# The sample's projections on two to four column groups of TensorE

## What was changed

Matmuls of the sample that each had a bank of their own now go to different groups of 32 columns of TensorE, and so to partitions 0, 32, 64 and 96 of one bank, interleaved step by step over the contraction. The three tiles of a retention head share a bank, two value tiles do (in the second of each two slabs), u shares one with g, and an out-projection has four parts: its two halves of the columns, each with the even and the odd steps apart. ScalarE and VectorE read the tiles at the new partitions, and VectorE adds the even and the odd parts, two more operations of 16x512 for each layer. A sample projection waits for its bank ahead of its first matmul, no longer on it.

```diff
-            def sample_proj(i, w):
+            def sample_proj(i, tiles):
                 pt, free = take(('sp', i), next_bank('ring', RING))
+                need(free)
                 for k in range(8):
-                    ins = pe.matmul(pt[0:NS, :], XTs[:, k, :], w(k), start=(k == 0), stop=(k == 7))
-                    if k == 0:
-                        held(ins, free)
+                    for r, w in enumerate(tiles):
+                        ins = pe.matmul(pt[32 * r:32 * r + NS, :], XTs[:, k, :], w(k), start=(k == 0), stop=(k == 7))
                 ins.then_inc(sp_full, 1)
...
-                sample_proj(3 * h, lambda k: col[3 * h % 6][:, :, k, :])
-                sample_proj(3 * h + 1, lambda k: row8[(3 * h + 1) % 6][:, k, :])
-                sample_proj(3 * h + 2, lambda k: row8[(3 * h + 2) % 6][:, k, :])
+                sample_proj(h, (lambda k: col[3 * h % 6][:, :, k, :],
+                                lambda k: row8[(3 * h + 1) % 6][:, k, :],
+                                lambda k: row8[(3 * h + 2) % 6][:, k, :]))
...
-            def sample_out(i, src, s, banks):
-                pt, free = take(('sy', i), next_bank('ring', banks))
+            def sample_out(li, src, s, banks):
+                pt, free = take(('sy', li), next_bank('ring', banks))
+                need(free)
                 for t in range(16):
-                    ins = pe.matmul(pt[0:NS, :], src[:, t, :], row4[(s + t // 4) % 6][:, t % 4, i % 2 * 512:(i % 2 + 1) * 512],
-                                    start=(t == 0), stop=(t == 15))
-                    if t == 0:
-                        held(ins, free)
+                    for nh in range(2):
+                        r = 32 * (2 * nh + t % 2)
+                        ins = pe.matmul(pt[r:r + NS, :], src[:, t, :], row4[(s + t // 4) % 6][:, t % 4, nh * 512:(nh + 1) * 512],
+                                        start=(t < 2), stop=(t > 13))
                 ins.then_inc(sy_full, 1)
...
-                    if hf == 1:
-                        if s == 0:
-                            need((strn_dve, strn_no[('x', 0)] + 1))
-                        sample_proj(12 + s, lambda k: row8[sl % 6][:, k, :])
+                    if hf == 1 and s % 2 == 1:
+                        need((strn_dve, strn_no[('x', 0)] + 1))
+                        sample_proj(H + s // 2, (lambda k: row8[(sl - 1) % 6][:, k, :], lambda k: row8[sl % 6][:, k, :]))
...
+                    if t == 4:
+                        pt, free = take(('u',) + u, next_bank('ug', (0, 1, 2, 3)))
+                        take(('g',) + u, home[('u',) + u])
+                        need(free)
+                        if ugm[late] > 1:
+                            need((m_dve, ugm[late] - 1))
+                        for k in range(8):
+                            ins = pe.matmul(pt[0:NS, :], XTs[:, k, :], col[su % 6][:, :, k, :], start=(k == 0), stop=(k == 7))
+                            if k == 7:
+                                ins.then_inc(u_full, 1)
+                            ins = pe.matmul(pt[32:32 + NS, :], XTs[:, k, :], col[sgl % 6][:, :, k, :], start=(k == 0), stop=(k == 7))
+                        ins.then_inc(g_full, 1)
...
             def sample_residual(li):
...
                 for nh in range(2):
-                    dve.scalar_tensor_tensor(r, r, ALPHA, bank[home[('sy', i)]][0:NS, :], ALU.mult, ALU.add)._wait_ge(sy_full, i + 1).then_inc(sy_dve, 1)
+                    dve.scalar_tensor_tensor(half[nh], half[nh], ALPHA, part[2 * nh], ALU.mult, ALU.add)._wait_ge(sy_full, li + 1).then_inc(sy_dve, 1)
+                for nh in range(2):
+                    dve.tensor_tensor(half[nh], half[nh], part[2 * nh + 1], ALU.add)._wait_ge(sy_dve, 4 * li + nh + 1).then_inc(sy_dve, 1)
```

More of the change, by code:

```diff
@@ L340, in slab_free @@
             if k < 4:
-                return (sp_full, 13 + k) if hf else (v_full, 8 * k + 8)
+                return (sp_full, H + 1 + k // 2) if hf else (v_full, 8 * k + 8)
             if k < 12:
@@ L373, in bank_read @@
                 return strn_dve, strn_no[a] + 1
+            if k == 'sp':
+                return sp_act, 3 * a[0] + 3 if a[0] < H else 2 * a[0] + H + 2
             done = {'sg': sg_act, 'sc': sc_dve, 'kT': kd_act, 'pu': s_dve, 'su': ss_dve, 'po': on_act,
-                    'spos': sop_dve, 'sp': sp_act, 'sy': sy_dve, 'fl': fl_act, 'set': set_dve}[k]
-            return done, {'set': 8 * a[0] + 9, 'spos': 2 * a[0] + 2}.get(k, a[0] + 1)
+                    'spos': sop_dve, 'sy': sy_dve, 'fl': fl_act, 'set': set_dve}[k]
+            return done, {'set': 8 * a[0] + 9, 'spos': 2 * a[0] + 2, 'sy': 4 * a[0] + 4}.get(k, a[0] + 1)
         def tensor_program(pe):
@@ L610, in tensor_program @@
                     need((strn_dve, strn_no[('g', 3)] + 1))
-                    for i in range(2):
-                        sample_out(i, gTs, 12, RING + (PO,))
+                    sample_out(0, gTs, 12, RING + (PO,))
                 if tc == 11:
@@ L666, in tensor_program @@
                     su, sgl = 20 + 16 * hf + 2 * fg, 21 + 16 * hf + 2 * fg
-                    for kind, sl, full in (('u', su, u_full), ('g', sgl, g_full)):
+                    if t == 4:
[10 more added lines that the diff above has]
+                        ins.then_inc(g_full, 1)
+                    for kind, sl, full in (('u', su, u_full), ('g', sgl, g_full)) if t < 4 else ():
                         pt, free = take((kind,) + u, next_bank('ug', (0, 1, 2, 3)))
@@ L671, in tensor_program @@
                         for k in range(8):
[L672 to L675, removed]
+                            ins = pe.matmul(pt, col[sl % 6][:, t, k, :], XT[:, 2 * hf + bl, k, :], start=(k == 0), stop=(k == 7))
                             if k == 0:
@@ L693, in tensor_program @@
                         need((strn_dve, strn_no[('y', 3)] + 1))
-                        for i in range(2, 4):
-                            sample_out(i, yTs, 44, (0, 1, 2, 3))
+                        sample_out(1, yTs, 44, (0, 1, 2, 3))
                     for nh in range(2):
@@ L739, in sample_in @@
             def sample_in(h):
+                act.wait_ge(sp_full, h + 1)
                 for k in range(3):
-                    i = 3 * h + k
-                    act.wait_ge(sp_full, i + 1)
-                    src = bank[home[('sp', i)]][0:NS, :]
+                    src = bank[home[('sp', h)]][32 * k:32 * k + NS, :]
                     if k == 0:
@@ L829, in scalar_program @@
                         act.activation(gelu[i % 3][:], bank[home[('v', hf, s, j)]], AF.Gelu)._wait_ge(v_full, i + 1).then_inc(gv_act, 1)
-                    if hf == 1:
-                        act.wait_ge(sp_full, 13 + s)
-                        if s == 0:
+                    if hf == 1 and s % 2 == 1:
+                        act.wait_ge(sp_full, H + 1 + s // 2)
+                        if s == 1:
                             act.wait_ge(r_st[2], 16 * 6)
                             act.wait_ge(r_st[3], 16 * 6)
-                        act.activation(gvs[:, s * 512:(s + 1) * 512], bank[home[('sp', 12 + s)]][0:NS, :], AF.Gelu).then_inc(sp_act, 1)
+                        for i in range(2):
+                            act.activation(gvs[:, (s - 1 + i) * 512:(s + i) * 512], bank[home[('sp', H + s // 2)]][32 * i:32 * i + NS, :], AF.Gelu).then_inc(sp_act, 1)
                 for u in ugs:
@@ L853, in scalar_program @@
                         act.wait_ge(p_dve, q - 1)
-                    act.activation(tanh[q % 2][:np_, :], bank[home[('g',) + u]][:np_, :], AF.Tanh, scale=0.5)._wait_ge(g_full, q + 1).then_inc(th_act, 1)
+                    r = 0 if u[2] < 4 else 32
+                    act.activation(tanh[q % 2][:np_, :], bank[home[('g',) + u]][r:r + np_, :], AF.Tanh, scale=0.5)._wait_ge(g_full, q + 1).then_inc(th_act, 1)
             for i in range(4):
@@ L995, in sample_residual @@
             def sample_residual(li):
-                for nh in range(2):
[L997 to L1002, removed]
-                    dve.scalar_tensor_tensor(r, r, ALPHA, bank[home[('sy', i)]][0:NS, :], ALU.mult, ALU.add)._wait_ge(sy_full, i + 1).then_inc(sy_dve, 1)
-                dve.wait_ge(sy_dve, 2 * li + 2)
+                if li == 0:
+                    dve.wait_ge(xs_ld, 16)
+                else:
+                    dve.wait_ge(sxb_act, 1)
+                part = [bank[home[('sy', li)]][32 * i:32 * i + NS, :] for i in range(4)]
+                half = [Rs[:, nh * 512:(nh + 1) * 512] for nh in range(2)]
+                for nh in range(2):
+                    dve.scalar_tensor_tensor(half[nh], half[nh], ALPHA, part[2 * nh], ALU.mult, ALU.add)._wait_ge(sy_full, li + 1).then_inc(sy_dve, 1)
+                for nh in range(2):
+                    dve.tensor_tensor(half[nh], half[nh], part[2 * nh + 1], ALU.add)._wait_ge(sy_dve, 4 * li + nh + 1).then_inc(sy_dve, 1)
+                dve.wait_ge(sy_dve, 4 * li + 4)
```

(3 more changed lines are left out.)

## The computation

```python
def _retention_mixer(x, s0, pos, w_in, gn_gain, w_out):
    h = x @ w_in
    q, k, v, g = jnp.split(h, [RET_QKW, 2 * RET_QKW, 2 * RET_QKW + RET_VW], axis=-1)
    ...  # rotary on q and k, retention with state s0, per-head norm of o
    y = (jax.nn.silu(g) * o) @ w_out
    return y, s1

def _chunk_mlp_mixer(x, w_in, ln_g, ln_b, w_s, b_s, w_out):
    u, v, g = jnp.split(x @ w_in, 3, axis=-1)
    u = jax.nn.gelu(u, approximate=False)
    v = _layer_norm(jax.nn.gelu(v, approximate=False), ln_g, ln_b)
    mixed = ...  # causal mix of v within chunks of 128, plus b_s
    y = u * mixed * jax.nn.silu(g)
    return y @ w_out, v
```

## Baseline

| | |
|---|---|
| time, median of three runs | 1215.37 us (1215.14 to 1220.62) |
| the profiled execution's own time | 1211.39 us |
| its span on the slowest core | 1209.8 us |
| TensorE (PE) busy | 1119.5 us, 93% of the span |
| VectorE (DVE) busy | 753.2 us, 62% |
| ScalarE (ACT) busy | 446.9 us, 37% |
| GpSimd (POOL) busy | 529.0 us, 44% |
| the chain that ended last, by engine | PE 76%, DMA 8%, DVE 8%, issue 3% |
| mean granted TensorE clock, that core | 0.973 |

### One profiled run, no edit

How to read it: one execution, slowest core, us unless ns; L and a number is a source line. 1 busy time by engine, 2 the same in 40 slices (tenths; PEclk the granted TensorE clock), 3 DMA queues, 4 the chain that set the end, 5 groups by cost and what they waited for, 6 DMA issues and landing times.

```text
span 1209.8 us, 16616 instructions; the slowest of 8 cores (1200.4 to 1209.8 us)
## 1 busy us (share of the span) xinstructions
PE 1119.5 (93%) x5610; PEld 504.4 (42%) x5610; DVE 753.2 (62%) x1146; ACT 446.9 (37%) x651; POOL 529.0 (44%) x707
## 2 busy tenths in 40 slices
PE   4699998999899999968869989999999999999997
PEld 1244443444344434423324444444444444444443
DVE  1166656666666656748657856655567668555676
ACT  0256555655566555534212243333300333433200
POOL 4066656665666566634322211433332126333322
PEclk9899999999999999998989999999999999999998
DMA  9979877567755875798875769443353862532232
GB/s 158 196 207 240 216 217 207 176 187 209 209 183 185 220 188 188 184 238 186 171 207 146 203 135 183 100 70 70 70 127 134 151 114 40 109 59 50 67 109 103
DMA packets 103061, 187.97 MB, mean 155 GB/s; under 512 B 40112, under 2 KB 48592, under 8 KB 96560
## 3 DMA queue, kind: packets, MB, share of 16 engines
q1 hardware_dynamic: 77072, 98.69, 27.9%
q0 software_dynamic: 8496, 54.66, 27.5%
q10 hardware_dynamic: 17408, 33.56, 7.6%
HBM read 172.14 MB, written 61.01 MB: 193 GB/s over the span
## 4 chain that ended last, share of the span: by engine, by line
PE 76%; DMA 8%; DVE 8%; issue 3%; POOL 2%; SPq 1%; ACT 1%; DVEq 0%; ACTq 0%; POOLq 0%
PE ps L673 17%; PE ps L549 15%; PE ps L432 8%; PE ps L430 7%; PE ps L639 7%; PE ps L443 6%; DMA sb_stu<-st 3%; DVE sb_ropet L903 2%; PE ps L482 2%; DMA sb_slab<-w 2%; DMA sb_R<-x 2%; PE ps L490 2%; PE ps L471 1%; PE ps L513 1%; PE ps L563 1%
## 5 line engine op out<-in xcount | busy, mean ns | idle before, releaser
L673 PE MATMUL ps<-sb_XT,sb_slab 128*128 128x512 bf16 x1024 | 232.3, 381 | 3.0 <-ACT sb_gelu L851 2.8
L1314 POOL TENSOR_TENSOR sb_YT<-sb_gelu,sb_mixt 128x512 bf16<-128x512 f32 x64 | 81.3, 1270 | 147.8 <-DVE sb_mixt L1120 140.3
L673 PEld LDWEIGHTS ps<-sb_XT,sb_slab 128*128 128x128 bf16 x1024 | 97.9, 98 | 112.1 <-ACT sb_gelu L851 2.9
L430 PE MATMUL ps<-sb_XT,sb_slab 128*128 128x512 bf16 x512 | 123.3, 385 | 14.3 <-DMA sb_slab<-w 12.0
L432 PE MATMUL ps<-sb_slab,sb_XT 128*128 128x512 bf16 x512 | 125.5, 391 | 3.3 <-DMA sb_slab<-w 3.3
L443 PE MATMUL ps<-sb_slab,sb_XT 128*128 128x512 bf16 x512 | 123.9, 386 | 0.0
L549 PE MATMUL ps<-sb_slab,sb_gTi 128*128 128x512 bf16 x512 | 117.8, 388 | 4.8 <-DMA sb_gTi<-gscr 3.5
L916 DVE SCALAR_TENSOR_TENSOR sb_stu<-sb_stu,ps 128x1024 f32<-128x1024 f32 x64 | 78.0, 1219 | 69.6 <-PE ps L514 56.3
L732 ACT ACTIVATE sb_s1b<-sb_stu 128x1024 bf16<-128x1024 f32 x64 | 67.6, 1057 | 128.1 <-DVE sb_stu L916 126.7
L639 PE MATMUL ps<-sb_slab,sb_XT 128*128 128x512 bf16 x512 | 113.0, 382 | 1.4 <-ACT sb_gvs L835 1.4
L549 PE MATMUL ps<-sb_slab,sb_YT 128*128 128x512 bf16 x512 | 111.4, 379 | 1.7 <-POOL sb_YT L1314 1.7
(11 more groups left out here) (150 smaller groups left out, 1775.3 us busy)
## 6 DMA issues: line engine op xcount, KB each, us to landing
sb_slab<-w POOLq DMA_DIRECT2D x47, 1024.0 KB, 12.2
sb_stu<-st SPq DMA_DIRECT2D x64, 512.0 KB, 4.6
ss<-sb_stu ACTq DMA_DIRECT2D x64, 512.0 KB, 4.5
gscr<-sb_gt SPq DMA_DIRECT2D x64, 128.0 KB, 4.6
sb_R<-x SPq DMA_DIRECT2D x16, 512.0 KB, 4.6
x1scr<-sb_R SPq DMA_DIRECT2D x16, 512.0 KB, 3.5
sb_R<-x1scr SPq DMA_DIRECT2D x16, 512.0 KB, 4.0
y<-sb_R SPq DMA_DIRECT2D x16, 512.0 KB, 2.6
```

Of the source, the lines that this page charges most:

```text
L430: ins = pe.matmul(pt, col[s % 6][:, i, k, :], XT[:, b, k, :], start=(k == 0), stop=(k == 7))
L673: ins = pe.matmul(pt, col[sl % 6][:, t, k, :], XT[:, 2 * hf + bl, k, :], start=(k == 0), stop=(k == 7))
L1314: pool.tensor_tensor(YT[:, 4 * u[1] + u[2], 512 * u[3]:512 * u[3] + 512], gelu[q % 3][:], mixt[q % 2][:], ALU.mult).then_inc(yt_pool, 1)
```

## Timing with the edit

Run time went down by 0.84%.

| | before | after |
|---|---|---|
| time, median of six runs | 1216.87 us | 1205.79 us |
| the profiled execution's own time | 1211.39 us | 1203.98 us |
| its span on the slowest core | 1209.8 us | 1202.4 us |
| chain that ended last | PE 76%, DVE 8%, POOL 2% | PE 71%, DVE 10%, POOL 4% |

The ratio of the times is 0.9916, 95% interval 0.9894 to 0.9939: some 10 us faster, where 22 were forecast. (In some executions the cores of one die have a lower granted clock and end later, as in the run of after at 1270.56 us; the ratios leave such runs out, and of a profile with such a die the other die is read.)

The account below looks back on a forecast made before the run. TensorE was taken to bound the kernel where the change acts. Gains of 23 us at 0.32 us a step, 32 at 0.22, a likely 26, less 3 to 4 given back, made 22 us: 1193 us, between 1183 and 1205.

Parts of the forecast that it names:

- the two pairs of value tiles: Sample's value projections in the MLP: each pair falls from 3.6 to 2.6 us, two pairs giving 2 us.
- The step that both out-projections gain: Sample's two out-projections: each falls from 7.1 to 2.6 us on TensorE, together giving 9 us.
- the sum: Gains at 0.32 us a step: three heads 8, value pairs 2, u and g 4, out-projections 9: 23 us.
- a few us off for VectorE and loads of x where the heads end: Where the heads end, some gain returns to VectorE and loads of x: 3 to 4 us taken off.
- The price of a step: Each of a projection's eight steps: 0.25 to 0.32 us, weight load mostly exposed; at 0.22 us, 32 us gained.
- u and g: Sample's u and g projections: each pair falls from 3.6 to 2.6 us, four pairs giving 4 us.
- The rival by which each matmul waits for the load of the one before it: Sample's matmuls on other column groups: 232 at 0.10 us more each, 1239 us; chance of slower 0.03.
- heads 1 to 3: Sample projections of three retention heads: each head falls from 5.3 to 2.6 us, together giving 8 us.
- Head 0 gives nothing: After head 0's sample projections TensorE sits idle 11.6 us for the DMA-brought state, so no gain there.

## Looking back

### Why the forecast gain was twice the measured one

The forecast was 1193 us, between 1183 and 1205, and the time was 1205.79 us, ratio 0.9916 (0.9894 to 0.9939). The forecast held that TensorE would be spared most of the time of the sample's matmuls, and it was, by 34.9 us; but some 25 of these did not reach the end. The forecast had counted head 0's part as lost, 3.5 us, and 3 to 4 more.

**The main cause: a slab that comes free one slab later.** The forecast counted the two pairs of value tiles as 2 us gained and put nothing against them; this is the step that failed most. Paired, the third value slab is still wanted at the end of the fourth. GpSimd waits for it before it issues the next load, and the steps of the values' layer norm stand behind that load in its order: GpSimd idle 28.5 us, VectorE behind it 12.4, ScalarE 10.2, TensorE 9.3, and then 2 us more for the next matmuls, at a granted clock of 0.50. With that one load moved behind the layer norm, and all else as after, the wait fell to 1.4 us and the kernel took 1193.36 us, ratio to before 0.9846 (0.9772 to 0.992); the two stages concerned were 10.7 us shorter. In the kernel before, with none of the change's matmuls, releasing the value slabs in pairs (with one projection on another bank) made the same stall, 8.7 us, and a ratio of 1.0105 (1.006 to 1.0151). The prediction looked at what the matmuls take and not at what they hold: the line of the change by which a value slab waits for its pair's projection, and no longer for its own, carried the loss.

**The step that both out-projections gain (9 us of the sum) failed for the first and held in part for the last.** The first gave nothing: its stage took 228.7 us before and 230.0 after. Behind its matmuls VectorE sets the pace; a load of x makes it start 13.5 us late (11.2 before), its residuals and layer norms hold the mask that TensorE needs, and the change adds 1.4 us to them. With these matmuls put back in part, 2.6 us more of TensorE's time, the wait for VectorE fell by 2.6 us. In the last one TensorE was done 5.2 us sooner, more than the 4.5 counted, but the execution only 2.9: from its last matmul to the end it took 11.2 us in place of 8.9, and the chain that ended last runs through VectorE and GpSimd for the last 54 us, where before it stayed on TensorE to its last matmul. That VectorE limits the end is read from this chain and not tested. The forecast took a few us off for VectorE and loads of x where the heads end, but in the wrong size, and nothing at the end of the kernel. The Trainium skill warns of such a limit ("TensorEngine Tiling (Array Packing)", PSUM Bottleneck: behind a faster TensorE the emptying of PSUM may become the bottleneck). The trace agrees in kind: the engine behind TensorE took over, though by layer norms and a mask more than by reading the banks.

**The price of a step was too high.** The forecast took 0.25 to 0.32 us for a step of two, three or four column groups, from the read-out of the state, which is a single step. It is 0.22 us for all three: 1.90 us for the eight steps of a head, of a pair of value tiles or of an out-projection, 7.6 us for the four units of u and g. The 0.10 us that the single step showed above this, taken for an open load of weights, do not come back where steps follow each other; what they are in the single step stays open. The rival by which each matmul waits for the load of the one before it falls with the same figures. So heads 1 to 3 gave 10.5 us and not 8. The Trainium skill states of tiles that different ones can load weights and multiply in parallel ("TensorEngine Tiling (Array Packing)", Key Properties). The trace agrees: 24 loads of weights and 24 matmuls in 1.90 us.

**Head 0 gives nothing:** right. Its 24 matmuls fell from 5.35 to 1.90 us, but the wait behind them for the sample's state, which a DMA brings, was 13.0 us on the slowest core (11.6 before) and ended no sooner: at 61.2 us on the mean of the cores, and at 60.6 before.

**u and g,** 4 us of the sum: TensorE was spared 6.9 us there. With the stall gone the stage is 5.3 us shorter than before; a 2.4 us wait of the last out-projection for a bank that VectorE had yet to read, not there before, is more than the 1.6 us between the two.

In sum, on the means of the eight cores of one execution each: 34.9 us spared; 10.7 lost at the value slabs; 8.7 without effect in head 0 and the first out-projection, and 2.5 more in those two stages; 0.9 in the first half of the MLP, where a wait of 0.8 us for VectorE ahead of the second values is new; 1.6 at u and g; 2.3 behind TensorE's last matmul. That is 26.7, and 8.2 are left, close to the 8.1 us by which the mean span fell; the medians of the slowest cores fell by some 10. The 10.7 is shown by experiment, the 8.7 in half; the rest of the split is read from stages and rows.

That the kernel with the load moved took 1193.36 us, the very time of the forecast, is luck: its price of a step was too high, what the other engines take back was put too low, and the two errors cancel.

### What to carry to other kernels

Work that is put together to run side by side frees its inputs together, at the last one's end: look for every wait on those inputs and for what stands behind it on the same engine, above all on an engine that both issues loads and takes part in the computation. Matmuls with 16 output rows shared the array here two to four at a time for the price of one, but what that is worth has to be read stage by stage: heads 1 to 3 paid in full, the last out-projection 2.9 of 5.2 us, head 0 and the first out-projection nothing. A wait that shrinks by exactly what was added shows that the addition was free.

### What the runs showed of the hardware

Matmuls on different column groups overlapped even when they were issued tile after tile: 24 in three tiles took 3.64 us and 32 in four tiles 4.51 us, where one group alone takes 5.35 and 7.07 us and the interleaved order 1.90 us. Eight matmuls of one tile take eight steps of 0.22 us, and 24 started in program order, none ahead of its forerunner, would need at least 22 steps, 4.7 us. By these figures some matmuls must have started ahead of earlier ones for another column group; the records do not name a matmul's group, so this is inferred and not seen.

After an idle time of 9.29 us TensorE's granted clock was 0.50, its 1.2 GHz level, from 999 to 1003 us, and 0.99 in the 10 us that followed.
